# The V taps, silu and transpose of a gated-delta head moved to the round boundary, and its causal mask moved to another tile

## What was changed

V's three taps on VectorE move from slots 1, 3 and 5 of the next round to slots 57, 59 and 61 of the head's own round, and its silu on ScalarE from slot 6 to slot 62. The transpose of V on TensorE and its scaling on ScalarE move from `level_at(w) + 10` to slot 3, where TensorE now waits for V's silu, the attention matrix of that head and the output scaling of the head before; the first transpose of TI then waits for the V scaling. The causal mask is no longer multiplied into TI at slot 30 but is written, as TI times the mask, into AT at `front_at + 1`, and the attention product reads AT. MT is formed from the unmasked TI. The reload of TI waits for `gd_causal` in place of `gd_attn`, besides the store of the block inverses. The product of q with its growth moves from `level_at(w) + 7` to slot 4, one gate product from slot 9 to slot 2, and one ScalarE tile copy from slot 34 to slot 33.

```diff
--- before.py
+++ after.py
@@ -421,7 +421,7 @@
                     sp.dma_start(diagonal(t_plane), B_T.rearrange("p (r c) -> p r c", c=BLK)).then_inc(t_out, 16)
                     sp.dma_start(diagonal(tt_plane), B_TT[:, 0:SQ].rearrange("p (r c) -> p r c", c=BLK)).then_inc(tt_out, 16)
 
-                    sp.wait_ge(gd_attn, h + 1)
+                    sp.wait_ge(gd_causal, h + 1)
                     sp.wait_ge(t_out, 16 * (h + 1))
                     sp.dma_start(chunks(TI), whole(t_plane)).then_inc(ti_in, 16)
 
@@ -949,10 +949,12 @@
                     if g:
                         pe.wait_ge(go_scaled, g)
                     turn8(pa, k, gd_kturn)
-                if s == level_at(w) + 10:
+                if s == 3:
 
                     pe.wait_ge(gd_silu, 3 * g + 3)
-                    pe.wait_ge(inv_tt, NL * g + NL - 1)
+                    pe.wait_ge(gd_attn, g + 1)
+                    if g:
+                        pe.wait_ge(go_used, g)
                     turn8(pb, V_RAW, v_turned)
                 for l, b in enumerate(LEVELS):
                     at = level_at(w) + 4 * l
@@ -991,15 +993,12 @@
                         if l:
                             pe.wait_ge(inv_tt, NL * g + l)
                         else:
-                            pe.wait_ge(gd_attn, g + 1)
-                            if g:
-                                pe.wait_ge(go_used, g)
+                            pe.wait_ge(gd_vb, g + 1)
                         turn8(pb, TI, inv_turn)
                 at = chain_at(w)
                 if s == at + 1:
                     pe.wait_ge(inv_tt, NL * (g + 1))
                     pe.wait_ge(gd_qg, g + 1)
-                    pe.wait_ge(gd_vb, g + 1)
                 if w < GDN and s == key_sums_at(w) + 2:
                     pe.wait_ge(gd_root, 2 * w + 1)
                 if s >= at and (s - at) // 3 < NB:
@@ -1529,7 +1528,7 @@
             def gdn_front(h, s):
 
                 at = front_at(h)
-                if s in (16, 34, 49, 64):
+                if s in (16, 33, 49, 64):
                     gdn_tile(h, s // 16 - 1)
                 if s == 25:
                     gdn_silu(h, 0)
@@ -1562,6 +1561,8 @@
                 if s == at + 9:
                     act.wait_ge(gd_ss, 2 * h + 2)
                     A(cols_of_head(h, Q_NORM, 1), pa[:, HALF:HALF + NB], ACT.Sqrt, bias=eps[:, 0:1]).then_inc(gd_root, 1)
+                if s == 62:
+                    gdn_silu(h, 2)
 
             def gdn_back(g, w, s):
 
@@ -1570,9 +1571,7 @@
                     for n in range(NB):
                         last = A(ck(N[:, 2, :], n), ck(pa, n), ACT.Copy, scale=by_head[:, g % 2, DECAY_RK, n:n + 1])
                     last.then_inc(gd_kdec, 1)
-                if s == 6:
-                    gdn_silu(g, 2)
-                if s == level_at(w) + 10:
+                if s == 3:
                     act.wait_ge(v_turned, g + 1)
                     for n in range(NB):
                         last = A(ck(N[:, 3, :], n), ck(pb, n), ACT.Copy, scale=by_head[:, g % 2, K_NORM, n:n + 1])
@@ -2309,32 +2308,36 @@
 
                     dve.wait_ge(gd_kk, h + 1)
                     dve.wait_ge(gd_cols, 2 * h + 1)
-                    dve.wait_ge(gd_causal, h + 1)
+                    dve.wait_ge(gd_exp, h + 1)
                     for n in range(NB):
                         last = V.scalar_tensor_tensor(ck(MT, n), ck(pa, n), by_head[:, h % 2, BETA_RK2, n:n + 1], ck(TI, n), ALU.mult,
                                                       ALU.mult)
                     last.then_inc(gd_mt, 1)
-                if s == (30 if h else 53):
-
-                    dve.wait_ge(gd_exp, h + 1)
-                    V.tensor_tensor(chunks(TI), chunks(TI), over(cn("causal"), NB), ALU.mult).then_inc(gd_causal, 1)
-                if s == at + 5:
-
-                    dve.wait_ge(gd_attn_mm, h + 1)
+                if s == at + 1:
+
                     if h:
                         dve.wait_ge(ch_s_mm, NB * h)
+                    V.tensor_tensor(chunks(AT), chunks(TI), over(cn("causal"), NB), ALU.mult).then_inc(gd_causal, 1)
+                if s == at + 5:
+
+                    dve.wait_ge(gd_attn_mm, h + 1)
+                    dve.wait_ge(gd_causal, h + 1)
                     for n in range(NB):
-                        last = V.scalar_tensor_tensor(ck(AT, n), ck(pb, n), by_head[:, h % 2, R_K, n:n + 1], ck(TI, n), ALU.mult,
+                        last = V.scalar_tensor_tensor(ck(AT, n), ck(pb, n), by_head[:, h % 2, R_K, n:n + 1], ck(AT, n), ALU.mult,
                                                       ALU.mult)
                     last.then_inc(gd_attn, 1)
                 if s == at + 9:
                     query_cols(h)
                 if s == at + 10:
                     block_inverses(h)
+                if s in (57, 59, 61):
+                    tap(h, 2, (61 - s) // 2)
 
             def gdn_back(g, w, s):
-                if s in (1, 3, 5):
-                    tap(g, 2, (5 - s) // 2)
+                if s == 4:
+
+                    dve.wait_ge(gd_growth, g + 1)
+                    V.tensor_tensor(N[:, 1, :], N[:, 1, :], yt[:, g, :], ALU.mult).then_inc(gd_qg, 1)
 
                 for l, b in enumerate(LEVELS):
                     at = level_at(w) + 4 * l
@@ -2350,10 +2353,6 @@
                             dve.wait_ge(inv_turn, (NL - 1) * g + l)
                         V.tensor_tensor(even(TI, b), even(TI, b), pa[:, HALF:S].rearrange("p (a b) -> p a b", b=b),
                                         ALU.add).then_inc(inv_t, 1)
-                if s == level_at(w) + 7:
-
-                    dve.wait_ge(gd_growth, g + 1)
-                    V.tensor_tensor(N[:, 1, :], N[:, 1, :], yt[:, g, :], ALU.mult).then_inc(gd_qg, 1)
 
                 at = chain_at(w)
                 if s >= at and (s - at) // 3 < NB:
@@ -2415,7 +2414,7 @@
                     if (w, s) in ((GDN, 9), (GDN, 61)):
                         k = KT - 2 if s == 9 else KT - 1
                         lo_part(HGO, k, yt[:, k, :], hhi, hlo)
-                    if w >= 2 and s == (9 if w < GDN else 2):
+                    if w >= 2 and s == 2:
                         gdn_gate(w - 2)
                     if w:
                         gdn_back(w - 1, w, s)
```

More of the change, by code:

```diff
@@ L2316, in gdn_front @@
                     last.then_inc(gd_mt, 1)
-                if s == (30 if h else 53):
-                    dve.wait_ge(gd_exp, h + 1)
-                    V.tensor_tensor(chunks(TI), chunks(TI), over(cn("causal"), NB), ALU.mult).then_inc(gd_causal, 1)
+                if s == at + 1:
+                    if h:
+                        dve.wait_ge(ch_s_mm, NB * h)
+                    V.tensor_tensor(chunks(AT), chunks(TI), over(cn("causal"), NB), ALU.mult).then_inc(gd_causal, 1)
                 if s == at + 5:
                     dve.wait_ge(gd_attn_mm, h + 1)
-                    if h:
-                        dve.wait_ge(ch_s_mm, NB * h)
+                    dve.wait_ge(gd_causal, h + 1)
                     for n in range(NB):
-                        last = V.scalar_tensor_tensor(ck(AT, n), ck(pb, n), by_head[:, h % 2, R_K, n:n + 1], ck(TI, n), ALU.mult,
+                        last = V.scalar_tensor_tensor(ck(AT, n), ck(pb, n), by_head[:, h % 2, R_K, n:n + 1], ck(AT, n), ALU.mult,
                                                       ALU.mult)
```

## The program it belongs to

```python
def chunk_gated_delta_rule(q, k, v, g, beta):       # 8 heads, L = 1024, chunks, all float32
    ...
    decay = jnp.where(causal, jnp.exp(jnp.where(causal, diff, 0.0)), 0.0)
    kb = kc * bc[..., None]
    a_mat = jnp.where(strict, jnp.einsum('bhncd,bhnsd->bhncs', kb, kc) * decay, 0.0)
    rhs = jnp.concatenate([vc * bc[..., None], kb * jnp.exp(gcum)[..., None]], axis=-1)
    sol = lax.linalg.triangular_solve(a_mat, rhs, left_side=True, lower=True, unit_diagonal=True)
    u, w = sol[..., :Dv], sol[..., Dv:]
    attn = jnp.einsum('bhncd,bhnsd->bhncs', qc, kc) * decay
    def step(S, inp):
        q_i, k_i, u_i, w_i, g_i, attn_i = inp
        v_new = u_i - jnp.einsum('bhck,bhkv->bhcv', w_i, S)
        o = (jnp.einsum('bhck,bhkv->bhcv', q_i * jnp.exp(g_i)[..., None], S)
             + jnp.einsum('bhcs,bhsv->bhcv', attn_i, v_new))
        g_last = g_i[..., -1]
        k_dec = k_i * jnp.exp(g_last[..., None] - g_i)[..., None]
        S = S * jnp.exp(g_last)[..., None, None] + jnp.einsum('bhck,bhcv->bhkv', k_dec, v_new)
        return S, o
    ...

def gdn_mixer(h, w_in, conv_w, a_log, dt_bias, o_norm, w_out):
    ...
    proj = h @ w_in
    qkv, z, a, b = jnp.split(proj, [3 * W, 4 * W, 4 * W + H], axis=-1)
    qkv = jax.nn.silu(causal_depthwise_conv(qkv, conv_w))      # four taps
    q, k, v = jnp.split(qkv, 3, axis=-1)
    ...
    o = chunk_gated_delta_rule(q, k, v, g, beta)
    o = rms_norm(o, o_norm) * jax.nn.silu(z.reshape(B, L, H, GDN_DV))
    return o.reshape(B, L, W) @ w_out

def second_block(x, ...):
    ...                                     # layer A: gdn_mixer; layer B: shared_kv and fox_mixer
def reference(...):
    x = first_block(x, mem, positions, ...) # retention and pooling, cross attention, convolved feed-forward
    return second_block(x, ...)
```

## Baseline

| | |
|---|---|
| median of three runs | 3107.14 us (3103.49 to 3107.4) |
| profiled execution: own time, span | 3107.14 us, 3105.3 us |
| TensorE matmul busy | 2891.3 us, 93% of the span |
| TensorE weight load busy | 2340.3 us, 75% |
| VectorE busy | 1534.7 us, 49% |
| ScalarE busy | 802.7 us, 26% |
| GpSimd busy | 1057.7 us, 34% |
| chain of waits that ended last | PE 80%, DVE 11%, POOL 3%, issue 3%, ACT 3%, DMA 1% |

### Its profile

One profiled execution on the slowest core, in us unless ns is written; L12 is line 12 of the kernel. 1 busy time (PEld: TensorE's weight loads), 2 busy tenths in 40 slices (PEclk: granted clock), 3 DMA queues, 4 the chain that ended last, 5 costly groups with the idle time before them and its releaser, 6 DMA issues.

```text
span 3105.3 us, 35553 instructions
## 1 busy us (share of the span) xinstructions
PE 2891.3 (93%) x14278; PEld 2340.3 (75%) x14278; DVE 1534.7 (49%) x1903; ACT 802.7 (26%) x1137; POOL 1057.7 (34%) x473
## 2 busy tenths in 40 slices
PE   7999888989999999999988999999986999999996
PEld 5887677767788888888767888888774777777774
DVE  7334514122666665566845555666537344444434
ACT  4231202231100000000343434444322333333331
POOL 4232366214344444444411212222235333333223
PEclk9999999999999999999989999999997999999997
DMA  3111222001111111111212112222121111011112
GB/s 128 35 35 34 108 75 74 29 14 48 41 48 44 46 47 47 47 47 47 95 56 59 61 52 68 64 64 65 51 90 74 35 35 35 35 40 43 34 35 109
DMA packets 94228, 170.26 MB, mean 55 GB/s; under 512 B 30192, under 2 KB 56976, under 8 KB 93968
## 3 DMA queue, kind: packets, MB, share of 16 engines
q1 hardware_dynamic: 85120, 135.81, 13.4%
q10 hardware_dynamic: 8464, 30.48, 2.5%
q0 software_dynamic: 512, 2.07, 0.2%
HBM read 149.39 MB, written 18.94 MB: 54 GB/s over the span
## 4 chain that ended last, share of the span: by engine, by line
PE 80%; DVE 11%; POOL 3%; issue 3%; ACT 3%; DMA 1%; POOLq 0%; ACTq 0%; DVEq 0%; SPq 0%
PE gemm L517 18%; PE gemm L518 17%; PE gemm L519 17%; PE small L518 3%; PE small L517 3%; PE small L519 3%; PE small L591 3%; PE small L1095 2%; PE small L1117 2%; PE small L967 1%; DVE norm L1780 1%; PE small L1105 1%; POOL xres L495 1%; PE small L617 1%; DVE xres L2530 1%
## 5 line engine op out<-in xcount | busy, mean ns | idle before, releaser
L517 PE MATMUL gemm<-h_hi,w_hi 128*128 128x512 f32 x2688 | 1142.2, 425 | 89.1 <-DVE h_lo L1790 43.4
L518 PE MATMUL gemm<-h_lo,w_hi 128*128 128x512 f32 x2688 | 1074.7, 400 | 0.0
L519 PE MATMUL gemm<-h_hi,w_lo 128*128 128x512 f32 x2688 | 1073.8, 399 | 0.0
L450 POOL TENSOR_TENSOR w_hi<-w_raw,unit_col 128x1024 fp32r<-128x1024 f32 x174 | 341.3, 1962 | 1602.3 <-PE gemm L519 1452.0
L517 PEld LDWEIGHTS gemm<-h_hi,w_hi 128*128 128x128 f32 x2688 | 515.7, 192 | 210.1 <-issue 64.9
L519 PEld LDWEIGHTS gemm<-h_hi,w_lo 128*128 128x128 f32 x2688 | 512.8, 191 | 123.5
L518 PEld LDWEIGHTS gemm<-h_lo,w_hi 128*128 128x128 f32 x2688 | 515.5, 192 | 105.2 <-issue 6.5
L452 POOL TENSOR_TENSOR w_lo<-w_raw,w_hi 128x1024 fp32r<-128x1024 f32 x174 | 466.8, 2683 | 13.7
L486 POOL TENSOR_TENSOR w_hi<-w_raw,unit_col 128x1024 fp32r<-128x1024 f32 x32 | 60.6, 1893 | 374.6 <-PE gemm L519 374.6
L2049 DVE TENSOR_TENSOR norm<-gemm,norm 128x1024 f32<-128x1024 f32 x44 | 53.9, 1226 | 192.1 <-PE gemm L519 189.8
L517 PE MATMUL small<-act_hi,w_hi 128*128 128x512 f32 x352 | 139.3, 396 | 0.0
(11 more groups left out here) (379 smaller groups left out, 3758.3 us busy)
## 6 DMA issues: line engine op xcount, KB each, us to landing
w_raw<-w_stream SPq DMA_DIRECT2D x206, 512.0 KB, 3.2
x_spill<-xres ACTq DMA_DIRECT2D x16, 512.0 KB, 2.6
xres<-x_spill ACTq DMA_DIRECT2D x16, 512.0 KB, 7.6
xres<-x_t SPq DMA_DIRECT2D x8, 512.0 KB, 13.0
xres<-x_t ACTq DMA_DIRECT2D x8, 512.0 KB, 10.1
xres<-g_rows SPq DMA_DIRECT2D x8, 512.0 KB, 3.8
norm<-g_rows SPq DMA_DIRECT2D x8, 512.0 KB, 3.7
mt_plane<-xres SPq DMA_DIRECT2D x8, 512.0 KB, 3.2
```

The lines of the kernel that those rows point to most:

```text
L450: nc.gpsimd.tensor_tensor(whi[s][:, :, :], raw[s][:, :, :], unit, ALU.mult).then_inc(w_hi_done, 1)
L517: mm(dst, w_hi, a_hi, start=first, stop=False)
L518: mm(dst, w_hi, a_lo, start=False, stop=False)
L519: return mm(dst, w_lo, a_hi, start=False, stop=last)
```

## Measured

Slower: a run takes 1.8% more time than it did.

The changed kernel took 3161.24 us (3159.83 to 3163.43) against 3107.27 us, a ratio of 1.0176 with a 95% interval of 1.0158 to 1.0194: 54 us slower. The forecast was 3118 us, slower, with a range that ended at 3133.

What follows compares the result with a forecast made beforehand. TensorE was taken to bound the gated-delta stage. Late rounds 12, early rounds 4 and key scaling 2, minus 6 us of gain, made 12 us longer; predicted 3118 us, range 3102 to 3133, chance of slower 0.58.

Steps and rivals of the forecast that it cites:

- The new dependency at slot 3: TensorE needs V's silu at slot 3: stalls of 1.6 to 4.2 us, about 3 us, in four late rounds, 12 us.
- the taps: V's three taps on VectorE at the round end, taken as 3.91 to 6.55 us, ending between 2043.5 and 2046.1.
- the forecast's own sum: Late round end: gating product until about 2039.6, then taps, then silu of 1.06 us, against TensorE at slot 3 at 2043.0.
- Early rounds: Rounds before the late four: stall partly overlaps the old wait, taps delay the block inverses; some 4 us lost.
- the early transpose: V transpose of about 1.0 us fills the reload wait, some 4 us over four rounds, plus 1.7 us of its wait.
- The key scaling behind two silus: On ScalarE the key scaling falls behind two silus, costing about 2 us in all.
- The possible gain: Bounded by TensorE's wait for reloaded inverse blocks, 11.8 us over four rounds, and 1.7 us at the V transpose.
- The reload's new condition: Frees nothing: the reload also waits for the block inverses, which VectorE runs after the attention product.

## Looking back

### Why the prediction had the direction right and the size wrong

**The main cause of the 54 us.** Two reorderings each make TensorE wait on an engine that is itself held up. Moving V's taps, silu and transpose to the round boundary costs 30.7 us: the kernel with everything of the change except the ScalarE copy's new slot took 3141.57 us, and with the V path put back too, 3110.84 us. Moving one ScalarE tile copy from slot 34 to 33 costs 28 us by itself (3135.74 against 3107.65 us), and putting only that line back in the changed kernel saves 19.7 us. The causal mask's new tile and the rest come to about 3 us.

**The step that failed outright: the tile copy.** The change's description listed the move from slot 34 to 33, and the forecast gave it no term. At slot 33 ScalarE meets the copy ahead of the square root of the key sums, and stands 5.29 us until the eviction that the copy reads has ended; TensorE needs that root at slot 34. It stood idle 3.70 us in each of four late rounds (4 to 7), 14.8 us in all, and in three of them the clock was at half for about 3.4 us after it. The same four waits appeared when this line alone was changed. The trace of the kernel before held the price: there the root was taken at 2006.05, TensorE came to the matmul that waits for it at 2007.65, and the copy ran from 2008.66 to 2009.81. With the root and its table load (0.27 and 1.28 us) behind that copy, TensorE would have stood for some 3.7 us, by an estimate from these rows. The Trainium skill, "TensorE: Matmul & The Clock Gate", section "Architectural detail: the array is 16× 32×32, not 1× 128×128", states that ScalarE and VectorE are strict first-in, first-out queues; the trace agrees, with the root's table load at 2028.66, only behind the copy of 2027.50 to 2028.65.

**The new dependency at slot 3: right mechanism, too small.** The forecast had the taps end late, the silu after them, and TensorE waiting some 3 us in each of four late rounds, 12 us. The waits were 4.6 to 4.8 us, 19.0 us in all. The mis-sized term is the taps: taken as 3.91 to 6.55 us, they ran 7.39 us, because at their new place they lie over both GpSimd operations that split the next weight tile. With 7.39 us the forecast's own sum gives a wait of 5.0 us. With that split cut to an eighth, the taps took 4.22 us and TensorE waited 0.44 us in three of these rounds. The kernel before already had such a case, in the first round with taps of V, where both operations of the split (1635.02 to 1640.32) fell within them:

```profile
1634.01 7.38 DVE L2215 SCALAR_TENSOR_TENSOR xres<-xres,vec 128x1024 f32<-128x1024 f32 x3
```

**A term left out: the clock.** The forecast counted idle time only. After 4.8 us of idleness TensorE's granted clock was 0.50, that is 1.2 of 2.4 GHz, for 2.7 to 5.8 us, in which the same work takes some 1.4 to 2.9 us longer (estimated as half the stretch). Over the gated-delta rounds TensorE was busy for 675.59 us in place of 665.28 with almost the same matmuls: 10.3 us that no list of waits shows. Idle time gave the other 40.7 of the stage's 51 us.

**Early rounds: about even, by another wait. The last round: left out.** The rounds before the late four were put at some 4 us of loss, against some 6 us of gain from the early transpose. TensorE waited there 6.7 and 5.6 us for the output scaling of the head before, which slot 3 also requires and VectorE ran behind the block inverses, and 4.8 us for the query columns; in return the waits for the reloaded blocks went. From the first round's key products to the key transpose that opens round 4 TensorE took 275.1 us before (1609.26 to 1884.34) and 274.6 us with only the tile copy put back (1608.09 to 1882.71). That the net came out near the forecast is luck, since neither the scaling nor the query columns had a term. The last round had none either: it begins once z is evicted, now behind three taps, and TensorE waited 8.5 us there in place of 1.3.

**The key scaling behind two silus: too small as well, but covered.** It was put at 2 us. When the transpose was put back to its late slot with the taps and silu kept early, the scaling was the wait: 29.3 us in five rounds, and the kernel took 3150.92 us, 9 us more than with the early transpose. So the forecast's way of putting the loss on slot 3 was too narrow: the order on VectorE and ScalarE holds back two consumers, and whichever comes first shows the wait.

**What held.** The change was slower for a reason that was forecast, the V path at the round boundary. The possible gain was small and bounded by the wait for the reloaded blocks: it fell from 11.8 to 0.4 us, though TensorE waited in front of it instead. The reload's new condition freed nothing: with it, but without the V path, the wait was 11.6 us. The forecast of 3118 us lies 1 us below its own sum, 12 us on 3107.14 us.

### What to carry to other kernels

Where several engines walk one calendar, a move of one slot can put an operation that waits ahead of one that another engine needs; for each moved line, look up what stands beside it in that engine's order, and what it then waits for. Work that is moved into a stretch in which another engine holds it back must be priced there, not by its duration elsewhere. To a TensorE wait of several microseconds, add a share for the slow stretch that may follow it; here that was between nothing and some 3 us behind a wait of 3.7 us.

### What the runs showed of the hardware

A VectorE tap that starts while GpSimd runs a full-tile operation ends about 1.1 us after that operation: w_hi ended at 2066.69 and w_lo at 2069.97, the second tap ended at 2067.78 and the third at 2071.07, as if each ran only once GpSimd was through. The hold went both ways: the two GpSimd operations took 2.89 and 3.20 us here, and 1.89 and 2.38 us for the weight tile before (at 2048.27). These rows of the chain that ended last in the changed kernel show the three taps one by one (start, duration):

```profile
2063.74 1.21 DVE xres L2214
2064.97 2.81 DVE xres L2214
2067.81 3.26 DVE xres L2214
```

The Trainium skill, "SBUF — State Buffer", section "SBUF: two separate sides", states that VectorE and GpSimd share a port pair as an exclusive lock, which a VectorE operation with two SBUF inputs contends for with a GpSimd operation that reads SBUF, and which whichever starts first holds for its whole instruction. The trace agrees, with taps of 2.81 and 3.26 us in place of 1.21.

How long TensorE's clock stayed at half did not follow the length of the wait. Behind waits of 3.7 us in the changed kernel it was not lowered at all in one round and at half for about 3.4 us in three; in the run with the copy's move alone it was at half for 3.3, 5.4, 6.1 and 3.4 us behind the same waits. Behind waits of 4.8 us it was 2.7, 5.8 and 5.5 us, and behind waits of 6.0 us, in the run with the late transpose, 5.7, 8.0 and 5.8 us. What sets the length was not tested.
